# Seven half-size products for eight in eight projections of the second block

### What does this kernel compute?

```python
h = rmsnorm(x, norm_g[l]) * (1.0 + scale[:, None]) + shift[:, None]
proj = h @ w_in[l]
qkv, z_attn, u_pool, z_pool, g_attn, g_pool = jnp.split(proj, SPLIT_POINTS, axis=-1)
qkv = qkv.reshape(B, S, N_GROUPS, 3, HEADS_PER_GROUP, HEAD_DIM)   # 3 groups x (Q, K, V) x 512 columns
...
for gi, (win, dil) in enumerate(ATTN_GROUPS):
    o, lse = dilated_window_attention(qkv[:, :, gi, 0], qkv[:, :, gi, 1], qkv[:, :, gi, 2], dil, win // dil, bias_g)
...
```

### What was edited?

Each of the eight units is split in halves of tokens (A11, A21 the first halves of the channels, A12, A22 the second) and in quarters of its weights (B11 to B22). Instead of eight products of quarters it makes seven (P1 to P7), in Winograd's form of Strassen's scheme, each of 8 matmuls of 128x128 by 128 columns. VectorE makes four sums of token quarters once (S1 to S4) and four sums of weight quarters for every unit (T1 to T4; T3 takes the place of B12). Running sums stay in PSUM: in one bank P1, P6, P5 and P3 are added in turn, and ScalarE copies an intermediate state to SBUF after each (C11, C21, C22, C12); in two further banks P2, and P7 with P4, are made, and VectorE adds them to the copies (C11, C22, C21). TensorE makes P1 and P2 of the next unit in between the products of the present one. Beside this some semaphores of the first block are merged into two (`C_act`, `D_act`, `D_terms`), all edits like the one shown.

```diff
--- before.py
+++ after.py
@@ -447,6 +447,64 @@
         x3 = room(LOW, TT, D)
         LAST = (((0, 0, W), (1, W, D)), ((2, 0, W), (3, W, W + T), (4, W + T, D)))
         MERGED2 = MERGED
+
+
+        SPLIT = QKV_RUN[1:]
+        SUMS = SG.rearrange("p k t -> p (k t)").rearrange("p (n k t) -> p n k t", n=4, k=4)
+        spare_w = [[room(HIGH + 6144 + 1024 * n, 4, T) for n in range(3)],
+                   [MERGED.rearrange("p k t -> p (k t)")[:, 1024 * n:1024 * n + 1024].rearrange("p (k n) -> p k n", n=T) for n in range(2)]
+                   + [room(LOW - 3 * 1024, 4, T)]]
+
+        def split_weights(u):
+
+            w = room(RING + (unit2_no(SPLIT[u]) + slots[1]) % 3 * UNIT, KD, W)
+            quarters = {f"B{i + 1}{j + 1}": w[:, 4 * i:4 * i + 4, j * T:j * T + T] for i in range(2) for j in range(2)}
+            t1, t2, t4 = spare_w[u % 2]
+            return quarters | {"T1": t1, "T2": t2, "T3": quarters["B12"], "T4": t4}
+
+        def split_tokens(name):
+
+            if name[0] == "S":
+                return SUMS[:, int(name[1]) - 1]
+            i, j = int(name[1]) - 1, int(name[2]) - 1
+            return HT[:, 4 * j:4 * j + 4, i * P:i * P + P]
+
+        def split_bank(u, which):
+
+            name = {"U": f"{SPLIT[u % 2]} 0", "P2": f"{SPLIT[0]} 1", "P7": f"{SPLIT[1]} 1"}[which]
+            return proj_bank[proj_no(name) % 4]
+
+        ENDS = len(SPLIT) - 1
+
+        def split_turn(u):
+
+            ahead = [("P1", u + 1)] if u < ENDS else []
+            ahead2 = [("P2", u + 1)] if u < ENDS else []
+            return [("P6", u), ("P7", u), ("P5", u)] + ahead + [("P3", u)] + ahead2 + [("P4", u)]
+
+        split_run = [("P1", 0), ("P2", 0)] + [x for u in range(len(SPLIT)) for x in split_turn(u)]
+        copy_run = [("C11", 0)] + [x for u in range(len(SPLIT)) for x in
+                                   [("C21", u), ("C22", u)] + ([("C11", u + 1)] if u < ENDS else []) + [("C12", u)]]
+        add_run = [("C11", 0)] + [x for u in range(len(SPLIT)) for x in
+                                  ([("C21", u - 1)] if u else []) + [("C22", u)] + ([("C11", u + 1)] if u < ENDS else [("C21", u)])]
+
+        def multiplied(what, u):
+            return split_run.index((what, u)) + 1
+
+        def copied_out(what, u):
+            return copy_run.index((what, u)) + 1
+
+        def added_up(what, u):
+            return add_run.index((what, u)) + 1
+
+        def split_out(u, i, j):
+
+            name = SPLIT[u]
+            g = int(name[1])
+            if name[0] == "V":
+                return vK[g][:, i, j * T:j * T + T].rearrange("p (m n) -> p m n", m=2)
+            return (qT if name[0] == "Q" else kT)[g][:, 2 * j:2 * j + 2, i * P:i * P + P]
+
         fing = room(LOW + 2048, D)
         squares = SG.rearrange("p k t -> p (k t)").rearrange("p (j d) -> p j d", j=TT)
 
@@ -503,6 +561,8 @@
                 return sig("small_full"), small_no(f"mix2 {2 + 2 * int(name[-1])}") + 1
             if name.startswith("g2"):
                 return sig("proj_full"), proj_no(f"{name[:-1]}{2 * int(name[-1]) + 1}") + 1
+            if name in SPLIT:
+                return sig("split_full"), multiplied("P4", SPLIT.index(name))
             return sig("proj_full"), proj_no(f"{name} 1") + 1
 
         def expert_unit(e, u):
@@ -1520,8 +1580,58 @@
                         pe.wait_ge(sig(piece), 4 * j + m + 1)
                         mm = pe.matmul(ps[:, :], HT[:, k, j * P:j * P + P], w[:, k, :], start=k == 0, stop=k == KD - 1)
                 mm.then_inc(sig("proj_full"), 1)
-            for n in QKV_RUN[1:]:
-                (tokens2 if n[0] == "V" else channels2)(n)
+            def split_product(u, bank, a_name, b_name, first):
+
+                a, b = split_tokens(a_name), split_weights(u)[b_name]
+                for m in range(2):
+                    for k in range(4):
+                        cols = slice(m * P, m * P + P)
+                        lhs, rhs = (a[:, k, :], b[:, k, cols]) if SPLIT[u][0] == "V" else (b[:, k, cols], a[:, k, :])
+                        mm = pe.matmul(split_bank(u, bank)[:, cols], lhs, rhs, start=first and m == 0 and k == 0, stop=k == 3, skip_group_check=True)
+                mm.then_inc(sig("split_full"), 1)
+
+            def product_1(u):
+
+                unit2(SPLIT[u])
+                if u > 1:
+                    pe.wait_ge(sig("split_copied"), copied_out("C12", u - 2))
+                split_product(u, "U", "A11", "B11", True)
+
+            def product_2(u):
+
+                if u:
+                    pe.wait_ge(sig("split_added"), added_up("C11", u - 1))
+                split_product(u, "P2", "A12", "B21", True)
+
+            def split_unit(u):
+
+                pe.wait_ge(sig("split_weights"), 4 * u + 3)
+                pe.wait_ge(sig("split_copied"), copied_out("C11", u))
+                split_product(u, "U", "S2", "T2", False)
+                if u:
+                    pe.wait_ge(sig("split_added"), added_up("C21", u - 1))
+                split_product(u, "P7", "S3", "T3", True)
+                pe.wait_ge(sig("split_copied"), copied_out("C21", u))
+                split_product(u, "U", "S1", "T1", False)
+                if u < ENDS:
+                    product_1(u + 1)
+                pe.wait_ge(sig("split_copied"), copied_out("C22", u))
+                split_product(u, "U", "S4", "B22", False)
+                if u < ENDS:
+                    product_2(u + 1)
+                pe.wait_ge(sig("split_weights"), 4 * u + 4)
+                pe.wait_ge(sig("split_added"), added_up("C22", u))
+                split_product(u, "P7", "A22", "T4", False)
+                for _ in range(2):
+                    pe.nop().then_inc(sig("proj_full"), 1)
+
+            pe.wait_ge(sig("proj_out"), proj_no("V0 0") + 1)
+            product_1(0)
+            product_2(0)
+            pe.wait_ge(sig("split_sums"), 4)
+            pe.wait_ge(sig("proj_out"), proj_no("V0 1") + 1)
+            for u in range(len(SPLIT)):
+                split_unit(u)
 
             def scores(p, blocks):
 
@@ -1667,16 +1777,16 @@
             act.wait_ge(sig("D_gates"), 1)
-            do(act.activation(gx, gx, ACT.Sigmoid), "D_sig")
-            do(act.activation(ga, ga, ACT.Sigmoid), "D_sig")
-            act.wait_ge(sig("D_gelu"), 1)
...
@@ -1865,10 +1975,19 @@
             out("V0 0", vK[0][:, 0, :])
             modulated(1)
             out("V0 1", vK[0][:, 1, :])
-            for n in QKV_RUN[1:]:
-                g = int(n[1])
-                for b in range(2):
-                    out(f"{n} {b}", vK[g][:, b, :] if n[0] == "V" else (qT if n[0] == "Q" else kT)[g][:, 2 * b:2 * b + 2, :])
+            def split_copy(u, after, i, j):
+
+                act.wait_ge(sig("split_full"), multiplied(after, u))
+                src = split_bank(u, "U")[:, 0:T].rearrange("p (m n) -> p m n", m=2)
+                act.activation(split_out(u, i, j), src, ACT.Copy).then_inc(sig("split_copied"), 1)
+
+            split_copy(0, "P1", 0, 0)
+            for u in range(len(SPLIT)):
+                split_copy(u, "P6", 1, 0)
+                split_copy(u, "P5", 1, 1)
+                if u < ENDS:
+                    split_copy(u + 1, "P1", 0, 0)
+                split_copy(u, "P3", 0, 1)
 
             def exponentials(h):
                 act.wait_ge(sig("max_ready"), h + 1)
@@ -2545,6 +2664,50 @@
             modulated(1)
             do(dve.tensor_copy(G8, full("gate8")[0:8, 0:P]), "small_out")
             do(dve.memset(u0[:, :, 0:16], 0.0))
+
+            dve.wait_ge(sig("h_high"), 4 * TT)
+            for n, (a, b, op) in enumerate((("A21", "A22", ALU.add), ("S1", "A11", ALU.subtract), ("A11", "A21", ALU.subtract), ("A12", "S2", ALU.subtract))):
+                do(TTn(split_tokens(f"S{n + 1}"), split_tokens(a), split_tokens(b), op), "split_sums")
+
+            def split_weight_sums(u):
+
+                n = unit2_no(SPLIT[u])
+                dve.wait_ge(sig(f"unit2_in_{n % 3}"), 16 * (n // 3 + 1))
+                if u > 1:
+                    dve.wait_ge(sig("split_full"), multiplied("P4", u - 2))
+                w = split_weights(u)
+                for dst, a, b, op in (("T1", "B12", "B11", ALU.subtract), ("T3", "B22", "B12", ALU.subtract),
+                                      ("T2", "T3", "B11", ALU.add), ("T4", "B21", "T2", ALU.subtract)):
+                    do(TTn(w[dst], w[a], w[b], op), "split_weights")
+
+            def split_add(u, what, after, bank):
+
+                dve.wait_ge(sig("split_full"), multiplied(after, u))
+                dve.wait_ge(sig("split_copied"), copied_out(what, u))
+                v = split_out(u, int(what[1]) - 1, int(what[2]) - 1)
+                do(TTn(v, split_bank(u, bank)[:, 0:T].rearrange("p (m n) -> p m n", m=2), v, ALU.add), "split_added")
+
+            def banks_free(u, banks):
+
+                dve.wait_ge(sig("split_copied"), copied_out("C12", u))
+                for _ in range(banks):
```

(75 more changed lines are left out.)

### Where does the old version spend its time?

The page is one execution under the profiler, slowest core; times in us unless marked ns, Lnnn a source line. Parts: engine busy times, 40 slices in busy tenths (PEclk is TensorE's granted clock), DMA queues, the critical chain, the costliest instruction groups (busy, mean ns, idle before and its releaser), DMA issues.

```text
span 1748.2 us, 23236 instructions
## 1 busy us (share of the span) xinstructions
PE 1712.4 (98%) x9673; PEld 982.7 (56%) x9673; DVE 518.0 (30%) x1010; ACT 258.3 (15%) x430; POOL 28.8 (2%) x42
## 2 busy tenths in 40 slices
PE   8999999999999999999999999999999999999998
PEld 7787888888543433334333333333333338778885
DVE  2784368454431121111111111111112140016603
ACT  1323114002011111101010101010011021012200
POOL 1000000100000000000000000000000000000000
PEclk9999999999999999999999999999999999999999
DMA  9564332545799999999999999999999986332331
GB/s 325 192 259 169 145 121 99 179 171 197 269 407 422 414 428 427 428 426 429 427 427 428 428 426 429 428 428 426 427 427 428 428 353 229 144 145 98 137 145 50
DMA packets 65253, 540.41 MB, mean 309 GB/s; under 512 B 5514, under 2 KB 14276, under 8 KB 35744
## 3 DMA queue, kind: packets, MB, share of 16 engines
q1 hardware_dynamic: 58464, 527.31, 73.4%
q10 hardware_dynamic: 4560, 5.90, 1.2%
q0 software_dynamic: 2160, 6.17, 1.1%
HBM read 533.57 MB, written 5.78 MB: 309 GB/s over the span
## 4 chain that ended last, share of the span: by engine, by line
PE 92%; DMA 5%; DVE 1%; ACT 1%; issue 1%; SPq 0%; DVEq 0%; ACTq 0%
PE small L1380 24%; PE small L1422 12%; PE proj L756 10%; PE proj L1469 6%; PE proj L942 5%; DMA arena<-in_expert_w_gu 4%; PE proj L1556 4%; PE proj L1355 3%; PE small L1328 3%; PE small L1367 2%; PE small L1387 2%; PE small L1021 2%; PE small L777 2%; PE proj L766 2%; PE small L1487 2%; PE small L1618 2%
## 5 line engine op out<-in xcount | busy, mean ns | idle before, releaser
L1380 PE MATMUL small<-arena 128*64 128x512 f32 x2048 | 447.3, 593 | 7.0 <-DMA arena<-in_expert_w_gu 4.6
L1380 PEld LDWEIGHTS small<-arena 128*64 128x64 f32 x2048 | 151.0, 137 | 287.9 <-issue 274.0
L1422 PE MATMUL small<-arena 128*64 128x512 f32 x1024 | 226.8, 595 | 8.7 <-ACT arena L1814 8.0
L756 PE MATMUL proj<-arena 128*128 128x256 f32 x832 | 183.2, 380 | 0.7 <-DMA arena<-in_w_in_first 0.7
L2474 DVE TENSOR_SCALAR arena<-small 128x512 f32<-128x512 f32 x32 | 22.1, 691 | 544.9 <-PE small L1387 544.9
L756 PEld LDWEIGHTS proj<-arena 128*128 128x128 f32 x832 | 157.0, 190 | 22.9 <-DMA arena<-in_w_in_first 1.1
L1422 PEld LDWEIGHTS small<-arena 128*64 128x64 f32 x1024 | 74.5, 137 | 138.9 <-issue 138.9
L1639 ACT ACTIVATE arena<-proj 128x512 f32<-128x512 f32 (+2 forms) x92 | 53.2, 593 | 462.0 <-PE proj L756 118.4
L1469 PE MATMUL proj<-arena 128*128 128x256 f32 x512 | 111.0, 379 | 0.0
L1469 PEld LDWEIGHTS proj<-arena 128*128 128x128 f32 x512 | 97.3, 190 | 14.1 <-issue 1.0
L1810 ACT ACTIVATE arena<-arena 128x512 f32<-128x512 f32 x32 | 20.1, 630 | 495.4 <-DVE arena L2474 495.4
(11 more groups left out here) (451 smaller groups left out, 1527.4 us busy)
## 6 DMA issues: line engine op xcount, KB each, us to landing
arena<-in_expert_w_gu SPq DMA_DIRECT2D x128, 2048.0 KB, 21.0
arena<-in_expert_w_down SPq DMA_DIRECT2D x31, 2048.0 KB, 28.4
arena<-in_expert_w_down SPq DMA_DIRECT2D x33, 1536.0 KB, 30.6
arena<-in_w_in_first SPq DMA_DIRECT2D x20, 2048.0 KB, 8.6
arena<-in_w_in SPq DMA_DIRECT2D x16, 2048.0 KB, 7.4
arena<-in_expert_w_down SPq DMA_DIRECT2D x33, 512.0 KB, 20.3
arena<-in_w_ada SPq DMA_DIRECT2D x6, 2048.0 KB, 10.3
arena<-in_w_branch SPq DMA_DIRECT2D x4, 2048.0 KB, 8.3
```

Of the source, the lines that this page charges most:

```text
L756: mm = pe.matmul(ps[:, m * T:m * T + T], w[:, k, (2 * b + m) * P:(2 * b + m + 1) * P], XT[:, k, :], start=k == 0, stop=k == KD - 1)
L1380: mm = pe.matmul(bank[CAP * half:CAP * half + CAP, :], XG[:, k % 4, k // 4, :], w[:, k % 4, n * D + half * W:n * D + half * W + W], start= ...
L1422: mm = pe.matmul(y_bank[CAP * half:CAP * half + CAP, :], HM[:, m, u, :], w[:, half * W:half * W + W], start=u == 0 and m == 0, stop=u == 1 ...
```

### What were the times without the change?

| what | before |
|---|---|
| time, median of 3 runs (lowest to highest) | 1749.02 us (1748.79 to 1751.4) |
| the profiled execution's span | 1748.2 us |
| TensorE (PE) matmul busy | 1712.4 us, 98% of the span |
| weight loads (PEld), beside the matmuls | 982.7 us, 56% |
| VectorE (DVE) busy | 518.0 us, 30% |
| ScalarE (ACT) busy | 258.3 us, 15% |
| share of TensorE in the chain that ended last | 92% |
| mean granted TensorE clock | 0.997 |
| stretch 1448.4 to 1558.9 us (the eight units): TensorE / VectorE / ScalarE busy | 110.50 / 0.00 / 9.55 us |

### Faster or slower?

The kernel now needs 0.61% less time.

| what | before | after |
|---|---|---|
| time, median (lowest to highest) | 1748.95 us (1748.79 to 1751.4) | 1739.13 us (1738.99 to 1739.38) |
| ratio of after to before, 95% interval | | 0.9939 (0.9925 to 0.9953) |
| the profiled execution's span | 1748.2 us | 1737.6 us |
| TensorE matmul busy / weight loads | 1712.4 / 982.7 us | 1700.8 / 997.3 us |
| VectorE / ScalarE busy | 518.0 / 258.3 us | 570.5 / 261.1 us |

The account below looks back on a forecast made before the run. The prediction took TensorE alone to bound the stretch from the first value block to the attention scores. It summed 1749.0 - 10.3 (smaller products) + 0.8 (guessed extra steps) = 1739.5 us, range 1736.5 to 1745 us.

Parts of the forecast that it names:

- The sum: Whole kernel: 1749.0 us, less 10.3 us in the eight units' stretch, plus 0.8 us, gives 1739.5 us.
- the pitch of 112 ns: Stretch of the eight units: 896 records of 128 columns, each with its own weights, at 112 ns take 100.1 us.
- 7.2 us of work in a unit of 12.5 us: VectorE in each unit: four weight sums at 1.29 us and three additions at most 0.69 us each, one unit ahead.
- No wait: Between products: each awaited copy or addition has at least one other product, 1.79 us, to finish behind; no sizeable wait.
- 100.1 + 0.8 us: Stretch of the eight units: 100.1 us for its records plus a guessed 0.8 us.
- the 0.8 us: Added as a guess for the extra semaphore steps and the handover to the attention scores.
- What paces TensorE: Stretch before the change: streamed columns set the pace, not weight loads; 256 columns take 216 ns, 512 take 429 ns.
- The slower way: Changed products: pitch rises to 130 ns, 116.5 us, ending at 1755.2 us; slower by over 0.2% given 0.07.
- The rest of the kernel: After the stretch: what follows is also paced by TensorE, so the gain stays.

### Why was the prediction right?

The main cause of the measured outcome: an eighth of the products is gone, and TensorE, which alone bounds this stretch, gives nearly all of it back. With all eight products in the same half-width pieces the stretch took 114.34 us, with seven 100.79 us: 13.55 us less, of the 14.3 us that an eighth of these pieces takes. The pieces themselves had cost 3.99 us against the wider ones of before, which leaves 9.56 us. The time fell from 1748.95 to 1739.13 us; 1739.5 us had been forecast.

- **The sum.** An eighth of the 110.35 us of before would be 13.8 us. The smaller pieces first cost 3.99 us (the kernel before with all its matmuls cut to 128 columns: 114.34 us, and 3.9 us slower in time, 2.3 to 5.6). The eighth of 1024 records (a float32 matmul shows as two records) then saves 128 x 0.1117 = 14.30 us. One wait in the last unit costs 0.47 us, and the 32 records behind it took 3.84 us instead of 32 x 0.1117 = 3.57 us, 0.27 us more. That makes 9.57 us, and the stretch shrank by 9.56 us. The prediction took the pitch of 112 ns from a run of ten such matmuls elsewhere in the kernel, instead of half of the 216 ns of a 256-column record; over 896 records it held at 112 ns.
- **VectorE.** It was predicted to follow, with 7.2 us of work in a unit of 12.5 us. It was busy 46.73 of 100.79 us, 5.8 us a unit; sums took 1225 ns and additions 425 ns where 1285 and 692 ns had been taken as bounds. Some 26 us of extra sums made the stretch only 0.44 us longer, so the sums are off the path, with not quite 3 us to spare where the one short wait of 0.2 us arose.
- **No wait.** The prediction said that each copy or addition which TensorE waits for has another product to finish behind. That is true for the first seven units and false for the last one: there is no next unit's P1 to put between P5 and P3, so P3 waited 0.47 us for ScalarE's copy. The forecast of the stretch, 100.1 + 0.8 us, still met the measured 100.79 us, but by luck: the 0.8 us was a guess for semaphore steps and the handover to the scores, where the chain shows no gap, and the wait with its restart happened to cost 0.74 us.
- **What paces TensorE.** For the kernel before, the prediction had the columns set the pace and not the weight loads, and its rows bear that out: 216 ns a record with 256 columns, 429 ns with 512. It did not say that the two meet at 128 columns. With half of the columns taken out of four products in seven the stretch still took 100.68 us, so the columns do not set the 112 ns. With half of the weight columns taken out instead, the records inside a product ran at 110 ns, and sixteen records of the kernel before with half of both ran at 62 ns, so no fixed step sets it either. What is left is the 128-column weight load, 2 ns above the columns. That accounts for 2 of the 4 ns by which a record exceeds half of the old 216 ns; the other 2 ns stay open. The Trainium skill, in "TensorE: Matmul & The Clock Gate", section "LDWEIGHTS (loading the stationary operand)", has a load take its number of columns divided by 1.2, in ns, 107 ns here; the pitch in the trace agrees within 5 ns, while the record of a load lasts 192 ns. The Trainium skill, in "Perfetto Trace Analysis", section "Identifying the Most-Contended Engine", calls the matmuls' busy share no good measure of how close TensorE is to its peak, and points to the share of the peak operations and to the busy share of the weight loads instead. Here the share of the loads, overlapping records counted once, went from 77% to 99% of the stretch while the matmuls stood at 99.5% or more both times. But inside a product with half of the weight columns it was full as well (1.20 of 1.20 us), so in this trace the share was a hint, and the halved columns were the test.
- **The slower way,** a pitch of 130 ns from weight loads or waits between products, did not come: 54 products ran as one piece. The loads did turn out to be what paces the small records, but their price was already in the 112 ns.
- **The rest of the kernel.** What follows the stretch took 189.23 us after and 189.28 us before, so the gain was not given back.

### What carries over to other kernels?

A scheme that trades matmuls for sums pays where TensorE has no gaps and VectorE has many; price it with the pitch of the new, smaller shape, taken from a row of that very shape with its own weights, not from a fraction of the old one. Here that pitch was 112 ns against 108 ns for half of the old record, and over 896 records it took 3.5 us of the 13.8 us that an eighth of the old stretch would be. Before splitting on, find out what paces the new shape: halving the columns in four products of seven brought only 0.1 us here. A full busy share of the weight loads is a reason to look, and taking out half of the columns, or half of the weights, is the test. And walk through the last turn of a software pipeline by itself, because what covers a wait in the others is missing there.

### What did the runs show of the hardware?

- A float32 record took 112 ns with 128 weight columns and 128 streamed columns, 112 ns with 128 and 64, 110 ns with 64 and 128, and 62 ns with 64 and 64: with a weight of 128 columns, 64 streamed columns instead of 128 gained nothing.
- In the run with half-width weights in some products, going from one weight width to the other cost about 0.16 us each time, an average over 45 changes, more than the narrower loads saved inside the products (2 ns a record). The stretch grew from 100.79 to 107.07 us although four products in seven had half the weights to load. No run varied the number of changes.
- Ahead of the changed products, the granted clock over the same 5 us ranged from 0.56 to 0.90 in the six traces. Sixteen equal records that began there took 9.21 us in the trace with 0.56 and 7.68 us in that with 0.87, and most of the 0.99 us by which the spans of before and after differ outside the stretch comes from there.
